# Macaron encoder layer on 8 cores: weight-sum waits moved to their readers, copies and squares reordered, six down banks, three bank pairs in the last gates, later sums of squares

## The diff under test

- `wino`: the unit of weight sums is awaited only ahead of the products that read it (P6, P7, P5, P3).
- ScalarE in `wino`: a one-column Silu stands ahead of each third; in the first chunk the copy c2 goes ahead of the Silu; the squares of a job stand behind P7's copy, and no longer behind P3's Silu.
- `down_banks`: after a `WINO` third the 16 down outputs rotate over six banks, and no longer over four.
- `ple`: three pairs of banks take turns, and no longer two.
- The last norm: eight squares go to buffers of their own, TensorE's sums stand at later down outputs and after the first gate, and VectorE spreads the last eight normed outputs over gates 2 to 7, and no longer 1 to 5.

```diff
--- before.py
+++ after.py
@@ -80,6 +80,8 @@
 
 CHUNKWISE = tuple((n, 0) for n in range(1, NPASS)) + ((0, 2), (NPASS - 1, 2))
 
+LAST_SUMS = {4: (0, 1), 5: (2,), 6: (3, 4), 7: (5,), 8: (6,), 9: (7,), 13: (8,), 14: (9, 10), 15: (11, 12)}
+
 EARLY = {(1, 0, 2): (1, 1), (0, 1, 2): (0, 3), (1, 1, 2): (1, 3), (2, 1, 2): (2, 3)}
 
 WINO = tuple((n, 0, T) for n in (2, 3) for T in range(3)) + ((1, 1, 0), (2, 1, 0)) + tuple(
@@ -170,9 +172,9 @@
 
     if (n, w, T) not in WINO:
         return (0, 1, 2, 3)
-    own = wino_set(n, w, T, nch_of(T) - 1)
-    other = 3 * (1 - own)
-    return other, other + 1, other + 2, wino_banks(n, w, T, nch_of(T) - 1)[1]
+    other = 3 * (1 - wino_set(n, w, T, nch_of(T) - 1))
+    kb, ka, kd = wino_banks(n, w, T, nch_of(T) - 1)
+    return ka, other, other + 1, other + 2, kd, kb
 
 
 def plain_before(n, w, T):
@@ -419,6 +421,7 @@
     wg = [sb("wg%d" % i, [128, 512], BF16) for i in range(2)]
     tt_all = sb("tt", [128, 2, 512], F32)
     tt = [tt_all[:, i, :] for i in range(2)]
+    ready = sb("ready", [128, 1], F32)
     ones_bf = sb("ones_bf", [128, 128], BF16)
     bones = sb("bones", [128, 128], BF16)
     gains = sb("gains", [128, 32], F32)
@@ -547,6 +550,10 @@
         if (n, gi) in EARLY.values():
             return th[i % 2][:, :] if j < 8 else sqf[(j - 8) % NP]
         return sqf[i % NP]
+
+    def bare_square(j):
+
+        return sq[j % NSQ][:, :] if j < 8 else P[(j - 8) // 2][:, j % 2, :]
 
     def hd_at(n, w, T, m, s):
         return ffn_at(n, w) * 48 + T * 16 + down_order(n, w, T).index((m, s)) + 1
@@ -801,7 +808,7 @@
             if k == 0:
                 take(6 + s, s_ln, norm_at(n, gi, s) + 1)
             pe.wait_ge(s_sq, norm_ord(n, gi, j) + 1)
-            pe.matmul(ps[6 + s], lhsT=ones_bf[:, :], rhs=sq[j % NSQ][:, :],
+            pe.matmul(ps[6 + s], lhsT=ones_bf[:, :], rhs=bare_square(j),
                       start=(k == 0), stop=(k == 7)).then_inc(s_nsum, 1)
 
         def norm_sum(n, gi, s):
@@ -853,7 +860,7 @@
                 if d < ahead:
                     b = ps[banks[d]]
                 else:
-                    b = take(banks[d % 4], s_hd, hd_at(n, w, T, m, s))
+                    b = take(banks[d % len(banks)], s_hd, hd_at(n, w, T, m, s))
                 for c in range(nch - 1 if d < ahead else 0, nch):
                     if m == 0:
                         pe.wait_ge(s_act, group_at(n, w, c0 + c, s))
@@ -865,8 +872,9 @@
                     beat += 1
                 if job and job not in BARE and d < 2:
                     norm_sum(job[0], job[1], d)
-                if job == (NPASS - 1, 3) and d >= 2:
-                    bare_sum(job[0], job[1], d - 2)
+                if job == (NPASS - 1, 3):
+                    for j in LAST_SUMS.get(d, ()):
+                        bare_sum(job[0], job[1], j)
 
         def wino(n, w, T):
 
@@ -875,7 +883,8 @@
             for g, p in wino_order(T):
                 i = first + g
                 raw = unit(n, "gu", w, c0 + g)[:, :].rearrange("p (a k n) -> p a k n", a=2, k=8)
-                own = unit(n, "s", w, c0 + g)[:, :].rearrange("p (a k n) -> p a k n", a=4, k=4)
+                if p in (P6, P7, P5, P3):
+                    own = unit(n, "s", w, c0 + g)[:, :].rearrange("p (a k n) -> p a k n", a=4, k=4)
                 kb, ka, kd = wino_banks(n, w, T, g)
                 fresh = T == 0 and g < 2
                 if p == P1:
@@ -1065,14 +1074,14 @@
             for oc, (m, s) in enumerate(ple_order(n)):
                 a = n * 16 + oc
                 r = unit(n, "pg", m // 2)[:, :].rearrange("p (a k n) -> p a k n", a=2, k=8)
-                b = take(2 * (oc % 2), s_pth, a + 1)
+                b = take(2 * (oc % 3), s_pth, a + 1)
                 for k in range(8):
                     if m == 0:
                         pe.wait_ge(s_xn, norm_at(n, 3, s) * 8 + k + 1)
                     mm = pe.matmul(b, lhsT=r[:, m % 2, k, :], rhs=xn[n % 2][:, k, slab(s)],
                                    start=(k == 0), stop=(k == 7))
                 mm.then_inc(s_pl, 1)
-                b = take(2 * (oc % 2) + 1, s_plt, a + 1)
+                b = take(2 * (oc % 3) + 1, s_plt, a + 1)
                 for k in range(2):
                     mm = pe.matmul(b, lhsT=re_[:, k, m * 128:(m + 1) * 128], rhs=rt[:, k, slab(s)],
                                    start=(k == 0), stop=(k == 1))
@@ -1080,8 +1089,8 @@
                 if job and job[1] == 2 and oc < 2:
                     norm_sum(job[0], job[1], oc)
                 if job and job[1] == 3 and oc == 0:
-                    bare_sum(job[0], job[1], 14)
-                    bare_sum(job[0], job[1], 15)
+                    for j in range(13, 16):
+                        bare_sum(job[0], job[1], j)
 
         pe.wait_ge(s_cst, 4)
         walk(ffn, project, mix, wout, ple, norm)
@@ -1108,9 +1117,9 @@
             else:
                 act.wait_ge(s_hd, hd_at(n, gi // 2, 2, k, s))
             if (n, gi) in BARE:
-                if j >= NSQ:
+                if NSQ <= j < 8:
                     act.wait_ge(s_nsum, nsum_at(n, gi, j - NSQ))
-                out = sq[j % NSQ][:, :]
+                out = bare_square(j)
             elif k == 0:
                 act.wait_ge(s_xn, (norm_at(n, gi, s) - 1) * 8)
                 out = rstd[s][:, :]
@@ -1186,6 +1195,8 @@
                 act.wait_ge(s_plh, (n - 1) * 16)
                 act.wait_ge(s_mg, n * 16)
                 act.wait_ge(s_y, n * 16)
+            act.wait_ge(s_gain, 16)
+            act.activation(out=ready[:, :], in_=gains[:, 0:1], func=AF.Silu)
             for g, p in wino_order(T):
                 i, s = first + g, g % 2
                 before = acts + max(2 * g - 4, 0)
@@ -1195,24 +1206,28 @@
                     act.activation(out=c1[s], in_=ps[wino_banks(n, w, T, g)[0]],
                                    func=AF.Copy).then_inc(s_c1, 1)
                 if p == P6:
-                    act.wait_ge(s_g0, i + 1)
-                    act.activation(out=c1[s], in_=c1[s], func=AF.Silu).then_inc(s_l0, 1)
+                    if g > 0:
+                        act.wait_ge(s_g0, i + 1)
+                        act.activation(out=c1[s], in_=c1[s], func=AF.Silu).then_inc(s_l0, 1)
                     act.wait_ge(s_wp, product_at(n, w, T, g, P6))
                     act.activation(out=c2[s], in_=ps[wino_banks(n, w, T, g)[0]],
                                    func=AF.Copy).then_inc(s_c2, 1)
+                    if g == 0:
+                        act.wait_ge(s_g0, i + 1)
+                        act.activation(out=c1[s], in_=c1[s], func=AF.Silu).then_inc(s_l0, 1)
                 if p == P7:
                     out = take_th(s, s_act, acts + 2 * g + 2)
                     act.wait_ge(s_wp, product_at(n, w, T, g, P7))
                     act.activation(out=out, in_=ps[wino_banks(n, w, T, g)[2]],
                                    func=AF.Copy).then_inc(s_c3, 1)
+                    if job and job not in BARE:
+                        for j in share(g, nch_of(T), 16):
+                            square(job[0], job[1], j)
                 if p == P3:
                     act.wait_ge(s_act, before + 2 * (g > 1))
                     act.wait_ge(s_wp, product_at(n, w, T, g, P3))
                     act.activation(out=wg[s][:, :], in_=ps[wino_banks(n, w, T, g)[0]],
                                    func=AF.Silu).then_inc(s_l1, 1)
-                    if job and job not in BARE:
-                        for j in share(g, nch_of(T), 16):
-                            square(job[0], job[1], j)
 
         def ffn(n, w, T, job, att):
             c0, c1 = THIRDS[T]
@@ -1350,7 +1365,7 @@
                     norm_ln(job[0], job[1], 1)
                     norm_exp(job[0], job[1], 1)
                 act.wait_ge(s_pl, 2 * a + 1)
-                act.activation(out=take_th(oc % 2, s_plt, a + 1), in_=ps[2 * (oc % 2)], func=AF.Tanh,
+                act.activation(out=take_th(oc % 2, s_plt, a + 1), in_=ps[2 * (oc % 3)], func=AF.Tanh,
                                scale=0.5).then_inc(s_pth, 1)
 
         walk(ffn, project, mix, wout, ple, norm)
@@ -1518,7 +1533,7 @@
                 if T > 0:
                     dve.wait_ge(s_hd, hd_at(n, w, T - 1, m, s))
                 plain = att is None and (n, w, T) not in WINO
-                dve.scalar_tensor_tensor(out=h[n % 2][:, m, slab(s)], in0=ps[banks[d % 4]],
+                dve.scalar_tensor_tensor(out=h[n % 2][:, m, slab(s)], in0=ps[banks[d % len(banks)]],
                                          scalar=0.25 if plain else 0.5,
                                          in1=h[n % 2][:, m, slab(s)], op0=ALU.mult,
                                          op1=ALU.add).then_inc(s_hd, 1)
@@ -1637,7 +1652,7 @@
                     if n + 1 == NPASS:
                         dve.wait_ge(s_plh, n * 16)
                 dve.scalar_tensor_tensor(out=tt[oc % 2][:, :], in0=th[oc % 2][:, :], scalar=1.0,
```

(4 more changed lines are left out.)

## What the kernel has to compute

```python
def rms_norm(x, gain):
    y = x * lax.rsqrt(jnp.mean(x * x, axis=-1, keepdims=True) + EPS)
    return y * gain

def swiglu_ffn(x, w_gu, w_down):            # D_MODEL 1024, D_FF 2816
    g, u = jnp.split(x @ w_gu, 2, axis=-1)
    return (jax.nn.silu(g) * u) @ w_down
...
h = h + 0.5 * swiglu_ffn(rms_norm(h, ffn1_norm[i]), ffn1_w_gu[i], ffn1_w_down[i])
u = rms_norm(h, mix_norm[i])
...                                          # two chunked attentions, ya and yb
merged = ga * (ya @ w_proj_a[i]) + gb * (yb @ w_proj_b[i])
h = h + merged @ w_out[i]
h = h + 0.5 * swiglu_ffn(rms_norm(h, ffn2_norm[i]), ffn2_w_gu[i], ffn2_w_down[i])
ple_gate = jax.nn.sigmoid(rms_norm(h, ple_norm[i]) @ w_ple_gate[i])
h = h + ple_gate * (p[i] @ w_ple_proj[i])
```

## The kernel as it stood

| | |
|---|---|
| time, median of 3 runs | 2875.94 us (2874.99 to 2876.5) |
| span of the profiled execution, slowest core | 2875.6 us |
| cores, shortest to longest span | 2870.0 to 2875.6 us |
| mean granted TensorE clock | 0.997 to 0.998 of full |
| TensorE busy | 2817.0 us (98%) |
| VectorE, ScalarE, GpSimd busy | 1569.7, 1311.6, 504.0 us |
| chain that ended last | PE 88%, ACT 5%, issue 3%, DVE 1%, DMA 1% |
| one gate step of `ple` on VectorE (L1639 and L1643) | 0.68 and 0.69 us |
| one normed output (L1364), mean | 0.744 us |

### One profiled run, no edit

The page is one execution under the profiler, slowest core; times in us unless marked ns, Lnnn a source line. Parts: engine busy times, 40 slices in busy tenths (PEclk is TensorE's granted clock), DMA queues, the critical chain, the costliest instruction groups (busy, mean ns, idle before and its releaser), DMA issues.

```text
span 2875.6 us, 49720 instructions; the slowest of 8 cores (2870.0 to 2875.6 us)
## 1 busy us (share of the span) xinstructions
PE 2817.0 (98%) x14332; PEld 1266.8 (44%) x14332; DVE 1569.7 (55%) x2589; ACT 1311.6 (46%) x2092; POOL 504.0 (18%) x479
## 2 busy tenths in 40 slices
PE   6999999999999999999999999999999999999998
PEld 2444454444444444444445444444444444444443
DVE  3446646654566656665563545566555355546455
ACT  3122366643766562343346664343335667433223
POOL 0012200332031331220020032221011123220001
PEclk9999999999999999999999999999999999999999
DMA  8973733365286667344442112634443221225442
GB/s 200 226 168 106 176 101 117 113 145 132 60 211 136 168 165 194 122 142 133 154 130 76 60 66 63 202 111 132 140 147 96 73 66 57 70 88 171 137 142 101
DMA packets 101485, 366.58 MB, mean 127 GB/s; under 512 B 11760, under 2 KB 11760, under 8 KB 100976
## 3 DMA queue, kind: packets, MB, share of 16 engines
q1 hardware_dynamic: 79360, 284.22, 30.2%
q0 software_dynamic: 21872, 79.18, 14.5%
HBM read 325.61 MB, written 91.75 MB: 145 GB/s over the span
## 4 chain that ended last, share of the span: by engine, by line
PE 88%; ACT 5%; issue 3%; DVE 1%; DMA 1%; POOL 0%; ACTq 0%; DVEq 0%; SPq 0%; POOLq 0%
PE ps L830 23%; PE ps L860 19%; PE ps L1033 7%; PE ps L1056 4%; PE ps L1072 3%; PE ps L1041 3%; PE ps L919 2%; PE ps L924 2%; PE ps L893 2%; PE ps L900 2%; PE ps L912 2%; PE ps L975 2%; PE ps L907 2%; PE ps L886 2%; PE ps L961 2%
## 5 line engine op out<-in xcount | busy, mean ns | idle before, releaser
L830 PE MATMUL ps<-sb_xn,sb_ring 128*128 128x512 bf16 x3008 | 682.7, 382 | 12.9 <-DMA sb_ring<-w 7.9
L860 PE MATMUL ps<-sb_act,sb_ring 128*128 128x512 bf16 x2532 | 566.6, 379 | 2.1 <-DVE sb_h L1521 2.1
L830 PEld LDWEIGHTS ps<-sb_xn,sb_ring 128*128 128x128 bf16 x3008 | 283.3, 98 | 369.6 <-issue 50.9
L1521 DVE SCALAR_TENSOR_TENSOR sb_h<-ps,sb_h 128x512 f32<-128x512 f32 x384 | 261.9, 689 | 271.9 <-PE ps L860 270.9
L860 PEld LDWEIGHTS ps<-sb_act,sb_ring 128*128 128x128 bf16 x2532 | 241.0, 98 | 299.0 <-issue 17.2
L675 POOL TENSOR_TENSOR sb_rstd<-sb_rstd,sb_P 128x512 f32<-128x512 f32 x144 | 188.9, 1322 | 670.3 <-ACT sb_P L1127 667.9
L1305 ACT ACTIVATE sb_P<-ps 128x1024 bf16<-128x1024 f32 (+1 forms) x208 | 207.4, 997 | 216.8 <-PE ps L975 209.9
L1033 PE MATMUL ps<-sb_xn,sb_ring 128*128 128x512 bf16 x1024 | 231.4, 379 | 0.0
L1364 DVE SCALAR_TENSOR_TENSOR sb_xn<-sb_h,sb_gains,sb_rstd 128x512 bf16<-128x512 f32 x256 | 183.3, 744 | 27.1 <-ACT sb_rstd L1140 27.1
L949 PE MATMUL ps<-sb_xn,sb_ring 128*128 128x512 bf16 x832 | 195.9, 379 | 0.0
L1602 DVE SCALAR_TENSOR_TENSOR sb_tt<-sb_th,ps 128x512 f32<-128x512 f32 x128 | 87.6, 687 | 156.2 <-PE ps L1041 131.0
(11 more groups left out here) (116 smaller groups left out, 3837.1 us busy)
## 6 DMA issues: line engine op xcount, KB each, us to landing
sb_ring<-wb SPq DMA_DIRECT2D x379, 512.0 KB, 3.8
wb<-sb_ring SPq DMA_DIRECT2D x143, 512.0 KB, 5.9
sb_ring<-w POOLq DMA_DIRECT2D x99, 512.0 KB, 9.0
out<-sb_h POOLq DMA_DIRECT2D x24, 512.0 KB, 3.4
sb_h<-x SPq DMA_DIRECT2D x16, 512.0 KB, 11.8
sb_h<-x POOLq DMA_DIRECT2D x16, 512.0 KB, 7.6
out<-sb_h POOLq DMA_DIRECT2D x16, 256.0 KB, 2.3
sb_ring<-p POOLq DMA_DIRECT2D x4, 512.0 KB, 5.7
```

What stands on the lines that cost most here:

```text
L830: mm = pe.matmul(b, lhsT=r[:, e, k, :], rhs=xn[n % 2][:, k, slab(s)], start=(k == 0), stop=(k == 7))
L860: mm = pe.matmul(b, lhsT=r[:, m % 2, c, :], rhs=act_b[:, 2 * c + s, :], start=(c == 0), stop=(c == nch - 1), skip_group_check=(d < ahead))
L1521: dve.scalar_tensor_tensor(out=h[n % 2][:, m, slab(s)], in0=ps[banks[d % 4]], scalar=0.25 if plain else 0.5, in1=h[n % 2][:, m, slab(s)], ...
```

## A guess before measuring

TensorE, busy for 2817.0 of 2875.6 us, was taken to bound the kernel; 4.2 + 2.5 + 2.5 + 2.4 + 1.2 = 12.8 us of idle time won gave 2863 us, between 2859 and 2868 us.

## Measured

Change in run time: -0.44%.

The changed kernel took 2863.83 us (median of 5 runs) beside 2876.05 us for the kernel before; the ratio is 0.9956, 95% interval 0.9941 to 0.9972. It is 12.2 us faster, and 2863.0 us was forecast.

The account below looks back on a forecast made before the run.

Parts of the forecast that it names:

- ScalarE's work at the start of a third: Start of two FFN thirds: P5's 2.3 us wait for a copy goes, twice, less 0.25 us each for squares: 4.2 us.
- The four waits of the fourth product: P4, last chunk: four waits of 0.6 us, from squares ahead of P7's copy, go: 2.5 us.
- Six down banks: Down projections: six waits for a bank go, 2.1 us, and 0.4 us of smaller bank waits after them.
- Moving the wait: Last FFN, P1 of chunk 1: of 4.8 us only two products (1.7 us) and part of a slowed restart won: 2.4 us.
- The gates' wait of 1.7 us: Gates before the last FFN: three bank pairs remove it, but it comes back as waiting for T: 0.
- The part of the slow restart: Start of the last FFN: part of a slowed restart is won, counted within the 2.4 us.
- The tail: Last down projection and gates: square waits and a gate wait go, later normed outputs cost time; 1.2 us left.
- The later sums: Tail: TensorE's waits of 1.3 and 1.9 us for squares go, 3.2 us.
- the gates up to the eighth: Last gates: the gate wait of 1.5 us goes, but is not won.
- about 2 us more: Gate 8 ends about 2 us later, as VectorE has two more gate steps of 1.35 us ahead of the last output.
- The strongest way to the other side: VectorE and ScalarE give back the tail and most start gains, leaving 5 us: 2871 us, within 0.2%; chance of the same 0.06.

## Afterwards

### Why the prediction was right on the time, and where its steps were off

The prediction added up the idle time of TensorE at stage edges, since TensorE is busy for 98% of the span and the change takes no product away. It gave 12.8 us, 2863.0 us in all; measured were 12.2 us (2863.83 us against 2876.05 us, ratio 0.9956, interval 0.9941 to 0.9972). The total was right and several terms were not. That the errors cancelled was luck.

**The main cause: ScalarE's work at the start of a third.** The kernel before made the fifth product wait 2.33 us twice, for a copy of a partial sum that stood behind a Silu and its table load. Loading the table early and copying first took 2.50 us out at each of the two starts, 5.0 us between the two traces, the largest single gain. With both lines undone in the changed kernel, it took 2868.15 us instead of 2861.2 us (medians of core spans), 6.95 us more. The prediction had 4.2 us, as it left 0.25 us at each start for squares ahead of the next copy; between the two traces the squares cost nothing there. Undone alone the lines cost more than 5.0 us, because the late start now meets the squares behind the seventh product's copy: the trace shows 2.56 us and, 11 us later, another 0.61 us at each start, 6.3 us in all, and on two cores 1.2 us of slowed matmuls. The table load and the order share the gain: with only the early load taken out, the kernel took 2864.0 us, 2.8 us more, of which 1.09 us stand at each start. The Trainium skill, page "ScalarE: Activation LUTs", section "What ACT_TABLE_LOAD costs", puts every switch of set at about 2.66 us, a load of 1,283 ns and a drain of about 1,380 ns. The traces agree with the load, 1.28 us, and show the next activation 1.30 us after its start; putting the load back cost TensorE 1.09 us a start, not 2.66.

**Down banks and copies.** The four waits of the fourth product for a copy behind squares were forecast to give 2.5 us and gave 2.2 us. Six down banks were forecast at 2.5 us; the traces show 4.0 us, and with four banks put back the kernel took 2867.05 us, 5.85 us more, of which 4.6 us are waits for banks in the trace. The step that missed is the size: 0.37 us was read from the idle time in the row, where each wait moved the weight loads by 0.53 us; and a seventh wait, in the last down projection, was hidden behind the wait for a square and would have come out with it. The Trainium skill, page "Perfetto Trace Analysis", section "Matmuls", says that independent groups of matmuls should rotate through different PSUM banks, so that emptying one overlaps the next. The down projection agrees, 4.6 us. By that rule a third pair of banks in the gates would win too, and there it did not: with two pairs put back the kernel took 2860.8 us, 0.4 us less.

**Start of the last FFN.** In the kernel before, TensorE waited 4.8 us for a unit of weight sums there, at a product that does not read it. Moving the wait was forecast to give 2.4 us, because the product that does read it waits for VectorE's combination as well. The gates' wait of 1.7 us ahead of it, which the third pair of banks removes, was to give nothing. The traces show 2.95 us for both together, so the ceiling was read rightly: VectorE has no idle time through those gates, and TensorE now stops for it (2.85 us). The part of the slow restart that the forecast counted was not won: four matmuls behind the stop took 1.86 us in both kernels. With the wait put back at every product the median core took 2861.7 us, only 0.5 us more; but the transfer lands later on some cores, and the slowest core took 2865.0 us instead of 2863.4 us. In the metric the moved wait is thus worth 1.6 us by itself, beside three bank pairs. That it and the earlier end of the gates stand in for each other is argued from the traces and not shown: both undone together was not run.

**The tail, the step that failed.** The tail is the last down projection and the last gates, and 1.2 us were to be left of what is won there; nothing was. The lead over the kernel before was 12.87 us ahead of the last down projection and 12.81 us at the end. The later sums gave 3.8 us (3.2 us forecast) and the gates up to the eighth 2.0 us (1.5 us). Then gate 8 gave back 5.8 us where the forecast had 3.5 us (the 1.5 us and about 2 us more). The mechanism was right: the last eight normed outputs end with gate 7, two gate steps of VectorE later than before. Its size was not. The waits took 4.37 us of the lead, 0.9 us more than forecast, about half of it because TensorE came to gate 8 with 2.0 us won and not 1.5. The other 1.45 us stood in no term: after the stop, with TensorE busy for 0.75 us out of 4, the granted clock was 0.52 over the next 3 us. With the outputs spread over gates 1 to 5 again and all else as changed, the kernel took 2857.4 us, 3.8 us less, the wait in gate 8 fell from 4.0 to 1.5 us, and the slow matmuls were gone on all eight cores.

**What was not forecast.** With three bank pairs the sixteenth gate ends on the first pair, which the next stage takes first. Its first branch gate then waits for tanh: 0.65 and 0.59 us in two passes. With two pairs put back both waits were gone. At the start of two other thirds the fifth product waits 0.3 us for its copy, 0.45 us of lead each. No undone part took these two waits away; the one change that bears on ScalarE there and was not undone is the new place of the squares, so the cause stays open. These 2.1 us paid for the terms that were too small.

The strongest way to the other side, 5 us left of the gain, did not come about, as VectorE and ScalarE took back the tail but not the starts. The later sums in the last down projection (3.8 us) and the squares' new place (the 2.2 us at the fourth product) were not undone by themselves; their prices are read from the two traces alone. The prices of the undone parts overlap and do not add up to the 12 us.

### What to carry to other kernels

Ahead of a wait's price, ask what ends last once it is gone. Here the waits for ScalarE at the start of a third and for down banks were paid back in full, since nothing else stood behind them; those in front of a saturated VectorE came back one stage later, at a stop long enough to lower the clock. The idle time in a row is not the price of a wait: in the down projections a wait moved more than its row says (0.53 against 0.37 us), and at the fourth product its removal won less (0.55 against 0.64 us). A change in the rotation of banks has to be followed into the stage that takes the same banks next. Where the metric is the slowest core, look at every core before calling a wait cheap. Where an engine is saturated, let it do what the bottleneck needs first: ending the same eight outputs two gates sooner was worth 3.8 us.

### What the runs showed of the hardware

A stop of TensorE can be dearer than its length, and its length alone does not decide. In the changed kernel all eight cores wait 2.85 us at the start of the last FFN. On six of them the matmuls behind it are slow (1.86 us for four in place of 1.03 us, granted clock 0.58 over 4 us on core 2); on cores 4 and 7 they take 1.02 us at a granted clock of 1.00, and these two are 1.3 us better off. The fall can also come behind the first matmuls: on one core of the kernel with four down banks the four matmuls after a wait of 2.86 us took 1.29 us, and the next four 1.87 us. After gate 8, with TensorE busy for 0.75 us out of 4, the clock was 0.52 for 3 us, and all eight cores lost time in gate 9 (3.3 to 3.8 us in place of 2.16 us). In the run with earlier normed outputs, where the longest wait of that gate was 1.25 us, the matmuls kept their 0.59 us a pair, and gate 9 took 2.16 us on all eight cores.
